# A third place for the upper parts of split weight pieces, and splits one piece further ahead in one feed-forward and in the input projections

## The diff under test

A third place of 2048 columns (8 KB in each partition) is added for upper parts. It lies in its own tensor; the memory for it comes from a smaller reserve for dynamic DMA (1024 is asked for, in place of the default). A place is now written again once TensorE is done with the piece three before. In both layers of the first block the input projections split two pieces at the first projection where they split one, and none at the last where they split one. In the second layer's feed-forward two pieces are split at the start where one was, and so each later split there, and in its down projection, is of one piece further on. The norm at the start of the second block (`mix0`) had one split in it, which is gone.

```diff
+PIECES = 3
@@ piece
-    return g.ring[:, n % RING, w * h:w * h + w], g.piece_upper[p % 2][:, 0:w]
+    return g.ring[:, n % RING, w * h:w * h + w], g.piece_upper[p % PIECES][:, 0:w]
@@ upper_act
-        if p >= 2:
-            act.wait_ge(*g.moment(("piece used", p - 2)))
+        if p >= PIECES:
+            act.wait_ge(*g.moment(("piece used", p - PIECES)))
@@ proj_act
-        upper_act(g, act, 1 if name in (IN_ORDER[0], IN_ORDER[-1]) else 2)
+        upper_act(g, act, 0 if name == IN_ORDER[-1] else 2)
@@ proj_dve
-        lower_dve(g, dve, 1 if name in (IN_ORDER[0], IN_ORDER[-1]) else 2)
+        lower_dve(g, dve, 0 if name == IN_ORDER[-1] else 2)
@@ ffn1_act
-            upper_act(g, act, 1)
+            upper_act(g, act, 2 if l == 1 and t == 0 else 1)
@@ ffn1_dve
-            lower_dve(g, dve, 1)
+            lower_dve(g, dve, 2 if l == 1 and t == 0 else 1)
@@ second_block
-        split_act(g, e, "mix0", L, None, g.half_upper, 1)
+        split_act(g, e, "mix0", L, None, g.half_upper, 0)
-        norm_dve(g, e, "mix0", g.hT, L, lambda k, s: g.two_gains[:, k:k + 1], None, upper=g.half_upper, late=1)
+        norm_dve(g, e, "mix0", g.hT, L, lambda k, s: g.two_gains[:, k:k + 1], None, upper=g.half_upper)
@@ build
         g.piece_upper = [g.ring[:, RING, SLOT // 2 * i:SLOT // 2 * i + SLOT // 2] for i in range(2)]
+        g.piece_upper.append(g.sb_both("third_upper", SLOT // 2))
@@ kernel
-        nc = _bacc.Bacc("TRN2", target_bir_lowering=False, num_devices=1)
+        nc = _bacc.Bacc("TRN2", target_bir_lowering=False, num_devices=1, dynamic_dma_scratch_size=1024)
```

## The program it belongs to

```python
u = modulate(rmsnorm(x, norm1_g), shift, scale)
pool, naq, nak, nav, rq, rk, rv, gate = split(u @ w_in)      # eight input projections
x = x + g1 * (mixers(...) @ w_out)
v = modulate(rmsnorm(x, norm2_g), shift2, scale2)
a, b = split(conv3(v @ w_up) + conv_b)                       # feed-forward, D_FF = 2816
x = x + g2 * ((silu(a) * b) @ w_down)
```

## The kernel as it stood

| what | value |
|---|---|
| median of 3 runs | 2822.08 us (2820.62 to 2824.28) |
| span of the profiled execution | 2811.5 us (its own time is not given apart) |
| TensorE matmul busy | 2664.0 us, 95% |
| VectorE busy | 1820.9 us, 65% |
| ScalarE busy | 1462.4 us, 52% |
| granted TensorE clock, mean | 0.966 |
| chain that ended last | PE 85%, DVE 8%, ACT 4% |
| of it, the two splits | L531 2%, L521 1% |

### Profiler output for the unedited kernel

One profiled execution on the slowest core, in us unless ns is written; L12 is line 12 of the kernel. 1 busy time (PEld: TensorE's weight loads), 2 busy tenths in 40 slices (PEclk: granted clock), 3 DMA queues, 4 the chain that ended last, 5 costly groups with the idle time before them and its releaser, 6 DMA issues.

```text
span 2811.5 us, 38891 instructions
## 1 busy us (share of the span) xinstructions
PE 2664.0 (95%) x15416; PEld 2257.2 (80%) x15416; DVE 1820.9 (65%) x1912; ACT 1462.4 (52%) x1624; POOL 29.6 (1%) x40
## 2 busy tenths in 40 slices
PE   6999989999898999888899998899999999999998
PEld 4775678888786899777799986788888888888887
DVE  4224665543535776674355454688888889888887
ACT  3225343332325555522244444577777777777775
POOL 0002000000002000000000000000000000000000
PEclk9999999999999999998799999899999999999998
DMA  8456322222231445320044441699999999999996
GB/s 344 169 206 252 138 91 90 96 99 86 102 130 55 167 163 179 125 90 1 1 155 176 171 169 43 232 368 349 366 348 343 371 347 365 349 369 344 344 371 240
DMA packets 84359, 590.43 MB, mean 210 GB/s; under 512 B 9616, under 2 KB 10000, under 8 KB 19472
## 3 DMA queue, kind: packets, MB, share of 16 engines
q1 hardware_dynamic: 82800, 576.79, 55.0%
q10 hardware_dynamic: 1440, 11.93, 1.1%
HBM read 587.63 MB, written 1.05 MB: 209 GB/s over the span
## 4 chain that ended last, share of the span: by engine, by line
PE 85%; DVE 8%; ACT 4%; issue 1%; DMA 1%; DVEq 0%; POOL 0%; ACTq 0%; POOLq 0%; SPq 0%
PE banks L469 23%; PE banks L470 23%; PE banks L471 23%; PE banks L475 16%; DVE ring_rounded L531 2%; ACT ring_rounded L521 1%; PE banks L2869 1%; DMA ring<-in_stream 1%; PE banks L909 1%; DMA hT<-in_h 1%; DVE rstd L816 0%; DVE aT L2266 0%; ACT scratch L986 0%; DVE activations L1427 0%; DVE aT L832 0%
## 5 line engine op out<-in xcount | busy, mean ns | idle before, releaser
L531 DVE TENSOR_TENSOR ring_rounded<-ring,ring_rounded 128x2048 fp32r<-128x2048 f32 (+4 forms) x168 | 339.7, 2023 | 430.1 <-ACT ring_rounded L521 429.0
L470 PE MATMUL banks<-aT_rounded,ring_rounded 128*128 128x256 f32 (+1 forms) x1632 | 531.5, 326 | 0.0
L470 PE MATMUL banks<-ring_rounded,activations_rounded 128*128 128x512 f32 x1344 | 523.3, 389 | 0.0
L521 ACT ACTIVATE ring_rounded<-ring 128x2048 fp32r<-128x2048 f32 (+4 forms) x168 | 284.8, 1697 | 397.3 <-PE banks L471 381.7
L469 PE MATMUL banks<-aT_rounded,ring_rounded 128*128 128x256 f32 (+2 forms) x1120 | 339.0, 303 | 24.6 <-DVE aT_rounded L841 12.5
L470 PEld LDWEIGHTS banks<-aT_rounded,ring_rounded 128*128 128x128 f32 x1632 | 317.7, 195 | 23.8 <-issue 0.7
L471 PE MATMUL banks<-aT_rounded,ring_rounded 128*128 128x256 f32 (+2 forms) x1120 | 336.3, 300 | 0.0
L470 PEld LDWEIGHTS banks<-ring_rounded,activations_rounded 128*128 128x128 f32 x1344 | 252.7, 188 | 50.0
L3043 DVE TENSOR_TENSOR ring_rounded<-ring,aT_rounded 128x2048 fp32r<-128x2048 f32 x112 | 255.1, 2286 | 22.5 <-ACT aT_rounded L2961 21.5
L3043 DVE TENSOR_TENSOR ring_rounded<-ring,tables_rounded 128x2048 fp32r<-128x2048 f32 x112 | 254.0, 2286 | 23.5 <-ACT tables_rounded L2961 22.5
L2961 ACT ACTIVATE tables_rounded<-ring 128x2048 fp32r<-128x2048 f32 x112 | 215.0, 1920 | 85.2 <-DMA ring<-in_stream 75.3
(11 more groups left out here) (333 smaller groups left out, 4774.3 us busy)
## 6 DMA issues: line engine op xcount, KB each, us to landing
ring<-in_stream SPq DMA_DIRECT2D x501, 1024.0 KB, 6.0
ring<-in_stream SPq DMA_DIRECT2D x32, 704.0 KB, 5.2
ring<-in_stream SPq DMA_DIRECT2D x28, 768.0 KB, 6.0
activations<-in_rpb ACTq DMA_DIRECT2D x2, 1536.0 KB, 6.2
ring<-in_stream SPq DMA_DIRECT2D x6, 512.0 KB, 5.0
tables<-in_tab_b ACTq DMA_DIRECT2D x1, 2436.0 KB, 8.8
tables<-in_tab_a ACTq DMA_DIRECT2D x1, 2304.0 KB, 13.0
hT<-in_h ACTq DMA_DIRECT2D x1, 2048.0 KB, 16.0
```

Of the source, the lines that this page charges most:

```text
L470: pe.matmul(out, exact(upper), exact(w_lower), start=False, stop=False)
L521: act.activation(exact(upper), w, ACT.Copy).then_inc(g.s["act_pieces"], 1)
L531: dve.tensor_tensor(exact(w), w, rounded(upper), ALU.subtract).then_inc(g.s["dve_pieces"], 1)
```

## On the chip

The kernel needs nearly the same time, 0.38% less.

| kernel | median | ratio to before, 95% interval | span of the trace at hand |
|---|---|---|---|
| before | 2821.61 us (2814.81 to 2839.18, 20 runs) | | 2811.5 us |
| changed | 2805.07 us (2800.28 to 2828.11, 20 runs) | 0.9962 [0.9945, 0.9979] | 2800.5 us |

The change makes the kernel faster: by 0.38% as the ratio has it, by 16.5 us between the medians, by 11.0 us between the two traces. The 20 times of the changed kernel are not one cluster: 13 lie between 2800 and 2808 us with a mean granted TensorE clock of 0.964 to 0.966, and 7 between 2822 and 2828 us with 0.953 to 0.955. With one exception (2839 us) those of before lie between 2815 and 2824 us.

What follows compares the result with a forecast made beforehand. TensorE was taken to bound the kernel, with only its waits for split weight pieces to win: 3.7 + 5.3 + 0.8 + 1.5 = 11.3 us, less about 1 us, 10.3 us, giving 2811.8 us, between 2805 and 2820.

Steps and rivals of the forecast that it cites:

- The waits are the most that can be given back: Whole span: TensorE's 12 waits for the lower part, 12.6 us, are the most the waits can give back directly.
- The terms of the sum: Second layer's input projections 3.7, up projections 5.3, down projection 0.8, second block's norm and first projections 1.5: 11.3 us.
- One piece further ahead gives TensorE a second piece to work on: Up projections: second split follows the finished slab's convolution, leaving TensorE one piece; a second one removes five waits, 5.3 us.
- The last split stands behind the rotation; the change puts it ahead: Second layer's input projections: 3.7 us of waits, 2.9 us in one, where the last split follows VectorE's rotation.
- The down projection's 0.8 us and 1.5 of 2.7 us around the second block's norm: Down projection gives its 0.8 us wait; split leaving the norm lets VectorE reach the next sooner, 1.5 of 2.7 us.
- The first layer's projections show no wait, so the new order gives nothing: First layer's projections: no wait for a split, so the new order there gives nothing.
- About 1 us comes back elsewhere: About 1 us of waits returns elsewhere, taken off the 11.3 us to leave 10.3 us.
- The way to the slower side: Extra splits at stage starts delay evictions, or smaller DMA reserve slows experts' loads: 2830 us; chance of slower 0.05.

## Looking back

### Why the prediction was nearly right, and where it was not

The kernel was forecast at 2811.8 us, between 2805 and 2820, and took 2805.07 us in the median: the lower edge of the range. The gain was forecast as 10.3 us and is 16.5 us between the medians; the ratio of 0.9962 has 10.7 us, since it counts the 7 runs near 2823 us in. That this comes so near to 10.3 us is partly luck: it mixes 13 runs that gained more with 7 that gained nothing, and the forecast knew of no such mixture.

*The main cause.* A split is the rounding of a weight piece into two parts, an upper one by ScalarE and a lower one by VectorE, and a place is a buffer for an upper part. TensorE stood still for 12.6 us, in 12 waits for split pieces, and one wait of 0.8 us is left. With the third place alone 5.6 us are left, with the place and the new order of the splits in the projections 2.0 us. The place takes the wait of 22.0 us off ScalarE in the up projections; the new order in the projections takes the last split from behind the rotation. At the reciprocal of the second block's projections, near 1180 us, the two are 16.2 us ahead of the kernel before (the place alone 11.4 us), and the change as a whole 16.1 us. That is nearly the gain between the medians.

*"The waits are the most that can be given back": mis-sized.* The terms of the sum were 11.3 us, and the waits shrank by 11.8 us, but the time to that mark by 16.1 us. The step that fell short is to price a wait at its listed idle time. In the up projections matmuls start 0.12 us apart but are shown 0.28 us long, and the idle time is counted from the shown end of the last; behind the wait the second start is late once more. A wait listed with 1.05 us cost 1.32 us, by the starts of the matmuls. At 0.27 us more each, the five waits of the up projections come to about 6.6 us for 5.3 us listed, an estimate from those starts; the stage to the last SiLU became 6.8 us shorter at the same granted clock (0.98). The eleven waits that went come to about 14.8 us by the same working. The remaining 1.3 us of the 16.1 us have no cause shown; two traces of the unchanged kernel differ by 1.4 us at the last rotation (832.5 and 833.9 us).

The clock explains little of the 16.1 us: up to that mark it is at its lower level for 68.3 us in the changed kernel, for 71.7 us in the first trace of before and for 68.3 us in the second, and both of these reach the mark at 1183.2 us. In the stage of the gate projection it matters: the stage fell by 5.2 us, of which the wait listed with 2.9 us is 3.1 us by the starts, and a part of the rest goes with 3.4 us less at the lower clock. A kernel that kept this wait while the clock stayed up behind it took 70.6 us there, against 72.6 us before and 67.4 us changed. So the wait itself was worth 3.2 us, and the fall of the clock doesn't follow from it each time.

*"One piece further ahead gives TensorE a second piece to work on": wrong in what does most of it.* With the place added and the feed-forward's counts left alone, four of the five waits of the up projections were gone (1.1 us left of 5.3 us). What had delayed the split was ScalarE standing in front of a place that was still in use. The deeper order then took the last wait and gave 1.1 us in that stage (156.2 to 155.1 us, and 157.5 to 156.4 us, each pair at the same granted clock), although ScalarE waited for a place again, 14.5 us in ten waits. The rows of TensorE alone could not tell; the row of ScalarE's waits before (22.0 us for TensorE, in ten waits) would have.

*"The last split stands behind the rotation; the change puts it ahead": right*, shown by the kernel that has this and not the feed-forward's order, in which the wait of 2.9 us is gone and which has the whole gain (0.9961).

*The down projection's 0.8 us and 1.5 of 2.7 us around the second block's norm: right in size.* The 0.8 us went, and 1.9 of the 2.7 us.

*"The first layer's projections show no wait, so the new order gives nothing": right with the place* (the last rotation of the second layer comes 1.0 us earlier in all); with two places the same order makes them 26.4 us later.

*"About 1 us comes back elsewhere": held in kind.* Up to that mark TensorE's idle time fell from 84.67 to 74.24 us, by 10.4 us where the waits for splits shrank by 11.8 us, so 1.4 us came back in other waits (3.9 us against the second trace of before).

*The way to the slower side: missed.* The experts' loop lasts 983.2 us with the place alone, against 985.1 and 987.3 us in two traces of before, so no harm of the smaller DMA reserve shows. What can take the gain is the granted clock. In the last attention, whose code the change does not touch, it is at its lower level for 3.4 us in some kernels and for 51.2 us in others, and with the feed-forward before it that makes 402.7 or 418.7 us. The kernels with the place alone (1.0036) and with place and feed-forward (1.0024) lost all they had won to it: each of their runs is longer than the median of the kernel before beside them (2818.78 us). With a copy of 0.6 us put before the attention the latter had 0.9973. For the full change 7 of 20 runs lie 20 us above the others with a mean clock lower by 0.011, the same signature; that these too have their stretch in the attention is argued and not shown, as no trace of one is at hand.

The point at which the clock falls is not fixed by the program alone. The two traces of the unchanged kernel have equal marks from 1067.0 to 1221.6 us. Between 1136.8 and 1138.4 us TensorE starts one matmul in either, and the granted clock is 0.53 in the first and 1.00 in the second:

```profile
1136.80:1138.40 1.60, 0.11 (x1) 0.14 (x1) 1.51 (x4) 0.81 (x2) 0.00 (x0) 0.53 0.05 21
```

```profile
1136.80:1138.40 1.60, 0.09 (x1) 0.12 (x2) 1.51 (x4) 0.81 (x2) 0.00 (x0) 1.00 0.06 26
```

At the next marks they are 11.2 us apart (1310.4 and 1321.6 us). The Trainium skill, "TensorE: Matmul & The Clock Gate", section "What's actually happening", says that the activity the clock depends on is looked at on a beat that runs free of the kernel, so that the point of change moves from run to run. These two traces agree.

*The trace of before.* The forecast started from the median of 2822.08 us and so was not misled; but the loss of 9.3 us in the recurrence between the two traces is no effect of the change. A second trace of the unchanged kernel has 196.1 us there, and the changed one 194.4 us.

What stays open: which property of the moment decides how long the clock stays down. In six traces it fell 3.4 to 4.1 us after the attention's start and was back after 3.4 or 6.8 us; in two it fell 1.1 us after, and in one 2.1 us ahead of it, and these had 51.2 and 54.6 us. That is too few for a rule.

### What to carry to other kernels

When an engine waits for a buffer in the middle of its program order, look at what stands behind that wait: another buffer can be worth more than a deeper order, and a deeper order without it cost 2%. Price a wait of TensorE by the starts of the matmuls on both sides and not by the idle time listed: many short waits cost more than they show. Compare the stages of two traces by marks that both have, at the same granted clock, and take a second trace of the unchanged kernel before a difference in an untouched stage is explained. A saving below 1% can be hidden by the granted clock of a stage behind it, so try the parts of a change both alone and together, and read the mean clock beside each time.

### What the runs showed of the hardware

- The clock can stay at its lower level through a stage in which the profile shows TensorE at 10.00 of 10 us busy (52 matmuls), and at the higher level in the same stage at 7.82 of 10 us (62 matmuls). So busy shares at the two levels can't be compared: at the lower one each matmul is longer, and fewer of them fill the time.
- Extra work of 0.6 us was followed by 13.5 us less in the median (2825.72 to 2812.26 us, on two chips; 0.5% by the ratios to before). The traces differ by 3.8 us at 171 us already, so not all of it is the copy's.
- A third of the runs of one kernel (7 of 20) can be 20 us longer with the same code and data, and the mean clock of the run (0.954 against 0.965) says so.
- A wait of TensorE costs more than its listed idle time: 1.32 us by the starts of the matmuls for 1.05 us listed, and 3.1 us for 2.9 us. In a kernel that kept the latter wait, at the same granted clock of the stage (0.90), the stage was 3.2 us longer.
